# An experts stage whose TensorE program is cut into pages of 254 instructions, with a hinted branch from each page to the next

## The chip, the cores and the metric

One Trainium2 (trn2) chip, one core of it. The time is the device time of one launch in microseconds; the profile is that of one further execution. TensorE is PE, its weight loads are PEld, VectorE is DVE, ScalarE is ACT, GpSimd is POOL and SyncE is SP. A letter q behind an engine means its sequencer, the part that takes instructions one by one, waits for their semaphores and hands them to the engine.

## What is computed

One layer of a diffusion trunk for 1024 latent tokens and 128 context tokens, model width 1024: modulated norm, one input projection, a recurrent mixer beside an attention mixer, an output projection, then a second modulated norm and sixteen experts, and a final norm. The change lies in the experts, which take over half of the time. Each expert chooses its own tokens, 128 of the 1024 and 16 of the 128, so 144 in all:

```python
def expert_choice_ffn(h, router, e_gate, e_up, e_down):
    b, t, _ = h.shape
    cap = EC_FACTOR * t // N_EXPERTS
    aff = jax.nn.softmax(jnp.einsum('btd,de->bte', h, router).astype(jnp.float32), axis=-1)
    gate, idx = lax.top_k(jnp.swapaxes(aff, 1, 2), cap)
    bidx = jnp.arange(b)[:, None, None]
    xe = h[bidx, idx]
    hid = jax.nn.silu(jnp.einsum('becd,edf->becf', xe, e_gate)) * jnp.einsum('becd,edf->becf', xe, e_up)
    ye = jnp.einsum('becf,efd->becd', hid, e_down) * gate[..., None].astype(h.dtype)
    return jnp.zeros_like(h).at[bidx, idx].add(ye)
```

With 16 experts, width 1024 and a hidden width of 2816, the three weights of each expert are 11.5 MB apiece, in f32.

## The kernel before

The kernel runs in stages, each a block in which every engine has its own written-out list of instructions. Nothing schedules them: their order is that of the code. The last stage is `experts` (line 2251 on).

The hidden width is cut into steps of 256 columns. An expert has eleven such steps (`ND`), and all experts together 176 (`N`); a step is called n. For each, SP brings 1 MB of gate weights, 1 MB of up weights (tiles `wgu`, four buffers) and 1 MB of down weights (`wd`, six buffers). SP waits for the semaphores `gu_ps` and `used`, which PE raises when it has used a buffer.

PE computes three kinds of product in a step:

- the gate product by Strassen's scheme (`product`, its matmul on line 2508): seven products of halves in place of eight, 72 columns each (half of the 144 tokens). Some take sums of weights (`wsum`) or of tokens (`xsum`), which DVE makes ahead of time. A step has 56 such matmuls.
- the up product plainly (`up`, line 2516), 32 matmuls of 144 columns.
- the down product (`down`, line 2533), 32 matmuls of 144 columns, for a step some two steps back. It needs `hid`, which ACT and DVE make of gate and up.

The list interleaves them: for each of the seven q, eight gate matmuls, four or six up matmuls and four or six down matmuls, as `due` places them. Between them stand the transposes of an expert's incoming tokens and outgoing rows (`turned`, line 2449), at fixed steps (`between`). The function `mats` returns 1 for each step, so the up product never goes by Strassen, before and after the change.

Each matmul call here works in f32 with a 64-column half of the array (`CS` are the two halves), and becomes four instructions of PE: two weight loads and two matmuls.

PE's waits are written as `pe.wait_ge(sem, value)` ahead of the matmul that needs them: for weights (`g_in`, `d_in`), for the sums (`wsum_ok`), for `hid_ok`, and for the token and output tiles.

All instructions of an engine lie in memory one after another, and its sequencer has them brought by a DMA queue of their own, named instruction in the profile. In the expert stage before, PE's list has no branch: it is one straight run of about 87,000 instructions.

Of the kernel before, what the change touches and what calls it, by code (L numbers as in the profile page):

```python
# [106 lines left out]
class Link:  # L107
# [2142 lines left out]
def experts(K, A):  # L2250
# [6 lines left out]
    nc = K.nc  # L2257
# [4 lines left out]
    WG, WD = 4, 6  # L2262
# [16 lines left out]
    with ctx:  # L2279
# [24 lines left out]
        g_in = [sem(f"gate_up_in{i}") for i in range(WG)]  # L2304
        d_in = [sem(f"down_in{i}") for i in range(WD)]
# [3 lines left out]
        ts_ok, ws_ok, wsum_ok = sem("token_chain"), sem("weight_chain"), sem("weight_sums")  # L2309
# [38 lines left out]
        with nc.Block() as block:  # L2348
# [92 lines left out]

            @block.tensor
            def _(pe):
                def turned(b, out, src, n=P):

                    for c in CS:
                        if c.start < n:
                            c = slice(c.start, min(c.stop, n))
                            last = nc.tensor.matmul(bank[b][c, out], src[:, c], K.ident[:, :], start=True, stop=True)  # L2449
                    return last  # L2450

                def token(e, h):

                    if h == 0:
                        pe.wait_ge(x_in, 16 * e + 16)
                        if e >= 2:
                            pe.wait_ge(s_ok, 2 * e - 2)
                        if e == GROUP[0][1]:
                            pe.wait_ge(xp_ok, 4)
                        for g, (first_e, last_e) in enumerate(GROUP):  # L2460
                            if e == last_e + 1:
                                pe.wait_ge(sp_ok, 2 * g + 2)
                    elif e:
                        pe.wait_ge(xa_ok, e + 1)
                    for k in range(HALF):
                        at = h * HALF + k
                        last = turned(3 if e or h == 0 else 2, slice(k * P, (k + 1) * P), xe[:, at * P:(at + 1) * P])
                    last.then_inc(x_ps if h else xh_ps, 1)

                def prompt_token(g, h):  # L2470

                    if h == 0:
                        pe.wait_ge(xp_in, 16 * g + 16)
                        if g:
                            pe.wait_ge(s_ok, 2 * GROUP[0][1] - 2)
                    elif g:
                        pe.wait_ge(xp_ok, 2 * g + 1)
                    for k in range(HALF):
                        at = h * HALF + k
                        last = turned(3 if g else h, slice(k * P, (k + 1) * P), xp[:, at * P:(at + 1) * P])  # L2480
                    last.then_inc(xp_ps, 1)

                def prompt_output(g, h):

                    if h == 0:
                        pe.wait_ge(yc_ok, GROUP[g][1])
                        pe.wait_ge(xp_ok, 2 * len(GROUP))
                        pe.wait_ge(s_ok, 2 * GROUP[g][1])
                    else:
                        pe.wait_ge(sp_ok, 2 * g + 1)  # L2490
                    n = (GROUP[g][1] - GROUP[g][0]) * CAPP
                    for k in range(HALF):
                        last = turned(3, slice(k * P, (k + 1) * P), ypT[:, h * HALF + k, :], n)
                    last.then_inc(yp_ps, 1)

                def product(n, g, q):

                    s = n % WG
                    x, xs, ws, w = xT[n // ND % 2], xsum[n // ND % 2], wsum[n % 2], wgu[s][:, g, :, :]
                    k1, k2, f1, f2 = slice(0, HALF), slice(HALF, KD), slice(0, P), slice(P, 2 * P)  # L2500
                    t1, t2 = slice(0, HT), slice(HT, TOK)
                    a = (w[:, k1, f1], w[:, k2, f1], ws[:, 1, g, :, :], w[:, k1, f2], ws[:, 0, g, :, :],
                         ws[:, 2, g, :, :], w[:, k2, f2])[q]
                    b = (x[:, k1, t1], x[:, k2, t1], xs[:, 1, :, :], xs[:, 0, :, :], xs[:, 3, :, :], x[:, k2, t2],
                         xs[:, 2, :, :])[q]
                    for k in range(HALF):
                        for c in CS:
                            last = nc.tensor.matmul(bank[4 + 2 * (n % 2) + g][c, q * HT:(q + 1) * HT], a[:, k, c], b[:, k, :],  # L2508
                                                    start=(k == 0), stop=(k == HALF - 1))
                    return last  # L2510

                def up(n, i):

                    f, k = divmod(i, KD)
                    for h, c in enumerate(CS):
                        last = nc.tensor.matmul(bank[5 + 2 * (n % 2)][c, f * TOK:(f + 1) * TOK],  # L2516
                                                wgu[n % WG][:, 1, k, f * P + h * CH:f * P + (h + 1) * CH],
                                                xT[n // ND % 2][:, k, :], start=(k == 0), stop=(k == KD - 1))
                    return last

                def down(i):
                    n, r = divmod(i, UNITS)
                    e, j = divmod(n, ND)
                    b, k = divmod(r, KD)
                    if r == 0:
                        pe.wait_ge(d_in[n % WD], 16 * (n // WD + 1))
                        pe.wait_ge(hid_ok, n + 1)
                        if j == 0 and e:
                            pe.wait_ge(ya_ok, e)
                            pe.wait_ge(yv_ok, e)  # L2530
                    at = (k % PER_BANK) * TOK
                    for h, c in enumerate(CS):
# [14 lines left out]
                def output(e, h):  # L2547

                    if h == 0:
                        pe.wait_ge(ya_ok, e + 1)  # L2550
                        pe.wait_ge(yv_ok, e + 1)
                        if e < LASTE:
                            pe.wait_ge(xv_ok, e + 2)
                    elif e < LASTE:
                        pe.wait_ge(s_ok, 2 * e + 1)
# [4 lines left out]
                def output_last_prompt(k):  # L2560

                    last = nc.tensor.transpose(bank[5 + k // HALF][0:CAPP, (k % HALF) * P:(k % HALF + 1) * P],
                                               yT[:, k, CAP:TOK], K.ident[:, :])
                    if k % HALF == HALF - 1:
                        last.then_inc(yp_ps, 1)
# [18 lines left out]
                for n in range(N):  # L2584
                    e, j = divmod(n, ND)
                    if j == 0:
                        pe.wait_ge(xa_ok, e + 1)
                        pe.wait_ge(xs_ok, e + 1)
                    pe.wait_ge(g_in[n % WG], 32 * (n // WG + 1))
                    if n >= 2:  # L2590
                        pe.wait_ge(hid_ok, n - 1)
                    for q in range(QS):
                        if q == 2:
                            pe.wait_ge(wsum_ok, n + 1)
# [15 lines left out]
                pe.wait_ge(sp_ok, 4)  # L2610
                for k in range(KD):
                    output_last_prompt(k)
                pe.wait_ge(pick_ok, 3)
                for h in range(2):
                    pe.wait_ge(sp_ok, 2 * len(GROUP) + h + 1)
# [353 lines left out]
```

## Time and profile before

| | us |
|---|---|
| median of 3 runs | 3576.46 |
| lowest and highest | 3574.88, 3576.95 |
| the profiled execution | 3584.47 |
| its span, first to last instruction | 3582.8 |
| busy: PE | 3368.4 |
| busy: PEld | 2935.0 |
| busy: DVE | 1666.8 |
| busy: ACT | 754.6 |
| busy: POOL | 386.5 |

Times inside the trace count from the start of the span. The expert stage begins near 1496 us and reaches almost to the end. A busy time counts the time in which at least one instruction of the group ran; matmuls overlap, so the mean of one is longer than its share of the pace. An idle time stands with what ended it; "issue" means nothing that the profile shows.

### The profile page before, as it was taken

What the parts mean: (1) busy time and instruction counts of PE and PEld (TensorE: products, weight loads), DVE (VectorE), ACT (ScalarE), POOL (GpSimd) and SP (SyncE); (2) the same over time, 40 slices, a digit from 0 to 9 for tenths busy, and PEclk for the clock granted to TensorE, in tenths of its full rate; (3) what the DMA queues carried; (4) which work ended last, traced back from release to release, by engine and by line L of the source; (5) the groups of instructions that cost most, each with busy time, mean ns of one, the idle gap of its engine ahead of it and who ended that gap; (6) DMA issues with size and microseconds to landing.
All of it is one profiled execution on the core that took longest, in us unless ns stands there. A gap on an engine that the chain in (4) does not pass through costs nothing.

```text
span 3582.8 us, 137200 instructions
## 1 busy us (share of the span) xinstructions
PE 3368.4 (94%) x63906; PEld 2935.0 (82%) x63906; DVE 1666.8 (47%) x3890; ACT 754.6 (21%) x1815; POOL 386.5 (11%) x536
## 2 busy tenths in 40 slices
PE   7989889898999998399999999999999999999998
PEld 3575767667455545399999999999999999999998
DVE  4556667575344434644344434334343343443444
ACT  3434344343244433000000000000000000000002
POOL 0141514333211000000000000000001000000001
PEclk9999999999999998699999999999999999999999
DMA  8200000000311113498787888887888878887885
GB/s 356 72 5 9 18 10 17 5 20 5 98 33 32 43 60 106 150 346 279 277 288 275 279 288 277 279 286 270 280 282 272 292 276 275 288 275 279 285 281 209
DMA packets 500295, 669.90 MB, mean 187 GB/s; under 512 B 31598, under 2 KB 438406, under 8 KB 496654
## 3 DMA queue, kind: packets, MB, share of 16 engines
q1 hardware_dynamic: 494030, 641.74, 51.0%
q0 software_dynamic: 5520, 19.34, 2.6%
q8 instruction: 502, 8.22, 0.9%
q14 instruction: 67, 0.55, 0.0%
q10 hardware_dynamic: 176, 0.05, 0.0%
HBM read 631.68 MB, written 28.30 MB: 184 GB/s over the span
## 4 chain that ended last, share of the span: by engine, by line
PE 57%; SPq 1%; DVE 0%; DMA 0%; issue 0%; ACT 0%; DVEq 0%
PE banks L2533 19%; PE banks L2516 19%; PE banks L2508 17%; PE banks L2449 2%; DMA e_wgu<-in_e_up 0%; SPq L2360 0%; SPq L2366 0%; SPq L2359 0%; SPq L2363 0%; DVE e_wd L2812 0%; DVE e_wgu L2812 0%; DVE e_wgu L2881 0%; DVE e_xe L2870 0%; ACT e_xp L2648 0%; ACT e_xT L2648 0%
## 5 line engine op out<-in xcount | busy, mean ns | idle before, releaser
L2516 PE MATMUL banks<-e_xT,e_wgu 128*64 128x144 f32 x11264 | 948.0, 286 | 0.0
L2533 PE MATMUL banks<-e_hid,e_wd 128*64 128x144 f32 x11264 | 939.3, 286 | 0.7 <-DVE e_hid L2762 0.7
L2533 PEld LDWEIGHTS banks<-e_hid,e_wd 128*64 128x64 f32 x11264 | 761.8, 137 | 1.3 <-issue 1.2
L2516 PEld LDWEIGHTS banks<-e_xT,e_wgu 128*64 128x64 f32 x11264 | 690.2, 137 | 0.0
L2743 DVE TENSOR_TENSOR e_gu<-e_first,banks 128x144 f32<-128x144 f32 x176 | 53.4, 304 | 965.8 <-ACT e_first L2629 886.5
L2629 ACT ACTIVATE e_first<-banks 128x72 f32<-128x72 f32 x176 | 40.7, 231 | 1503.4 <-PE banks L2516 1503.4
L2508 PE MATMUL banks<-e_xT,e_wgu 128*64 128x72 f32 x5632 | 250.4, 227 | 4.6 <-issue 3.4
L2508 PE MATMUL banks<-e_xsum,e_wsum 128*64 128x72 f32 x5632 | 249.7, 226 | 1.0 <-issue 1.0
L2508 PE MATMUL banks<-e_xsum,e_wgu 128*64 128x72 f32 x5632 | 249.9, 226 | 0.0
L2508 PEld LDWEIGHTS banks<-e_xT,e_wgu 128*64 128x64 f32 x5632 | 240.0, 137 | 5.0 <-issue 5.0
L2508 PEld LDWEIGHTS banks<-e_xsum,e_wgu 128*64 128x64 f32 x5632 | 239.5, 137 | 0.2 <-issue 0.2
L2508 PEld LDWEIGHTS banks<-e_xsum,e_wsum 128*64 128x64 f32 x5632 | 238.5, 137 | 1.1 <-issue 1.1
L606 PE MATMUL banks<-hT_x,wblk 128*128 128x512 f32 (+1 forms) x624 | 212.4, 495 | 0.0
L606 PEld LDWEIGHTS banks<-hT_x,wblk 128*128 128x128 f32 x624 | 102.5, 192 | 100.0 <-issue 98.4
L1398 DVE TENSOR_TENSOR r_TW<-r_TW,banks 128x256 f32<-128x256 f32 (+1 forms) x360 | 129.5, 392 | 80.7 <-PE banks L830 76.5
L2431 POOL DMA_INDIRECT scratch_ffn<-e_ye,idx x15 | 23.8, 1584 | 1210.2 <-DVE e_ye L2783 1210.2
L809 PE MATMUL banks<-r_TW,r_M 64*64 64x64 f32 x2880 | 123.0, 228 | 28.1 <-ACT r_TW L1069 18.0
L1377 DVE TENSOR_TENSOR r_X<-banks,level 128x128 f32<-128x128 f32 x360 | 98.2, 290 | 104.2 <-PE banks L809 100.3
L830 PE MATMUL banks<-r_TW,r_X 64*64 64x64 f32 x2880 | 122.0, 220 | 10.0 <-DVE r_X L1377 4.8
L809 PEld LDWEIGHTS banks<-r_TW,r_M 64*64 64x64 f32 x2880 | 97.0, 133 | 38.2 <-ACT r_TW L1069 22.9
L1639 PE MATMUL banks<-hT_x,wblk 128*128 128x512 f32 (+1 forms) x336 | 122.4, 501 | 2.7 <-PEq L103 2.7
L2508 PE MATMUL banks<-e_xT,e_wsum 128*64 128x72 f32 x2816 | 125.0, 226 | 0.0
(403 smaller groups left out, 4939.0 us busy)
## 6 DMA issues: line engine op xcount, KB each, us to landing
e_wgu<-in_e_gate SPq DMA_DIRECT2D x176, 1024.0 KB, 5.3
e_wgu<-in_e_up SPq DMA_DIRECT2D x176, 1024.0 KB, 8.5
e_wd<-in_e_down SPq DMA_DIRECT2D x176, 1024.0 KB
h_wmod<-in_w_mod SPq DMA_DIRECT2D x24, 1024.0 KB, 15.6
wblk<-in_w_in SPq DMA_DIRECT2D x22, 512.0 KB, 15.2
h_x<-in_x_sample SPq DMA_DIRECT2D x8, 512.0 KB, 6.9
wo<-in_w_out SPq DMA_DIRECT2D x2, 2048.0 KB, 10.9
scratch_ffn<-hT_x SPq DMA_DIRECT2D x8, 512.0 KB, 5.2
```

The source lines that it names most:

```text
L606: last = nc.tensor.matmul(bank[first + c][:, 0:n], wblk[buf][:, kc, :], K.hT[:, kc, at:at + n], start=(kc == 0), stop=(kc == KD - 1))
L809: last = nc.tensor.matmul(bank[4 + d][HS[h], i * CH:(i + 1) * CH], M[g % 3][f, d, i, 0, 0:CH], TW[g % 2][f, d, 0, i, :], start=True, stop= ...
L830: last = nc.tensor.matmul(bank[6 if d else 4][hs, at:at + CH], X[hs, d, i, :], TW[g % 2][hs, d, 1, i, :], start=True, stop=True)
L1377: V.tensor_tensor(X[:, d, :, :], bank[4 + d][:, 0:P].rearrange("p (i t) -> p i t", t=CH), K.level[:, d, lev, :].unsqueeze(1).broadcast_to( ...
L1398: V.tensor_tensor(tw, tw, both, ALU.add).then_inc(tw_ok, 1)
L1639: last = nc.tensor.matmul(piece_bank(p, n)[:, 0:m], wblk[b][:, kc, :], K.hT[:, kc, at:at + m], start=(kc == 0), stop=(kc == KD - 1))
L2449: last = nc.tensor.matmul(bank[b][c, out], src[:, c], K.ident[:, :], start=True, stop=True)
L2508: last = nc.tensor.matmul(bank[4 + 2 * (n % 2) + g][c, q * HT:(q + 1) * HT], a[:, k, c], b[:, k, :], start=(k == 0), stop=(k == HALF - 1))
L2516: last = nc.tensor.matmul(bank[5 + 2 * (n % 2)][c, f * TOK:(f + 1) * TOK], wgu[n % WG][:, 1, k, f * P + h * CH:f * P + (h + 1) * CH], xT[n ...
L2533: last = nc.tensor.matmul(bank[k // PER_BANK][c, at:at + TOK], wd[n % WD][:, b, k * P + h * CH:k * P + (h + 1) * CH], hid[n % 2][:, b, :], ...
L2629: nc.scalar.activation(first[:, 0:m, :], K.psum[:, b:b + m, 0:HT], ACT.Copy).then_inc(first_ok, 1)
L2743: V.tensor_tensor(gu[:, 0:m, 0:4:3, :], first[:, 0:m, :].unsqueeze(2).broadcast_to([P, m, 2, HT]), blocks(1, 2), ALU.add).then_inc(mix_ok, 1)
```

## The change

A class `Pages` is new. It first asks for an address on a border of 256 instructions (`addr_align`) and branches there. From then on `take(slots)` is called ahead of each wait (1 slot), each pair of matmul calls (8) and each transpose or last matmul (4). If the slots do not fit into 254, it ends the page with a branch to the next one, which begins with a prefetch hint that names the branch at its own end. Hint, up to 254 slots and branch make up to 256 instructions. In the experts' PE program all `pe.wait_ge` calls go by a helper `wait` that takes a slot first.

```diff
+class Pages:
+    SLOTS = 254
+
+    def __init__(self, nc, eng, name):
+        self.nc, self.eng, self.name, self.pages, self.used = nc, eng, name, 0, 0
+        eng.addr_align(256, offset=0, max_nops=0)
+        eng.br(name + "0")
+        nc.switch_bb(name + "0")
+        self.hint = eng.mark_branch_hint_location()
+
+    def take(self, slots):
+
+        if self.used + slots > self.SLOTS:
+            self.pages, self.used = self.pages + 1, 0
+            self.eng.br(self.name + str(self.pages)).branch_hint(self.hint)
+            self.nc.switch_bb(self.name + str(self.pages))
+            self.hint = self.eng.mark_branch_hint_location()
+        self.used += slots
...
             def _(pe):
+                pages = Pages(nc, pe, "e_page")
+
+                def wait(sem, value):
+                    pages.take(1)
+                    pe.wait_ge(sem, value)
...
                     for k in range(HALF):
+                        pages.take(8)
                         for c in CS:
                             last = nc.tensor.matmul(bank[4 + 2 * (n % 2) + g][c, q * HT:(q + 1) * HT], a[:, k, c], b[:, k, :],
                                                     start=(k == 0), stop=(k == HALF - 1))
...
-                    pe.wait_ge(g_in[n % WG], 32 * (n // WG + 1))
+                    wait(g_in[n % WG], 32 * (n // WG + 1))
```

The built program holds 350 such branches and hints on PE, and its matmuls stand in the same order as before. Two places show it. The first is PE's entry into the expert stage, with the transposes of the first tokens (`e_xe`, `e_xp`) and the first gate and up matmuls of step 0. Before:

```order
L2442 UNCONDITIONAL_BRANCH
L2449 MATMUL banks<-ident,e_xe 64x128 x16
L2449 MATMUL banks<-ident,e_xp 64x128 x16
L2508 MATMUL banks<-e_xT0,e_wgu0 64x72 x8
L2516 MATMUL banks<-e_xT0,e_wgu0 64x144 x4
```

Now:

```order
L2464 UNCONDITIONAL_BRANCH
L137 ISA
L138 UNCONDITIONAL_BRANCH
L140 BRANCH_PREFETCH_HINT
L2478 MATMUL banks<-ident,e_xe 64x128 x16
L2478 MATMUL banks<-ident,e_xp 64x128 x16
L2538 MATMUL banks<-e_xT0,e_wgu0 64x72 x8
L2547 MATMUL banks<-e_xT0,e_wgu0 64x144 x4
```

The request for the border (ISA), a branch to it and the first hint stand ahead of the transposes; the lines of the kernel moved by 29 to 32.

The second place is PE's list a little later, from the gate product with summed weights (`e_wsum1`) of step 1 to the first up matmuls of step 2. Before:

```order
L2508 MATMUL banks<-e_xsum0,e_wsum1 64x72 x8
L2516 MATMUL banks<-e_xT0,e_wgu1 64x144 x4
L2508 MATMUL banks<-e_xT0,e_wsum1 64x72 x8
L2516 MATMUL banks<-e_xT0,e_wgu1 64x144 x4
L2508 MATMUL banks<-e_xsum0,e_wgu1 64x72 x8
L2516 MATMUL banks<-e_xT0,e_wgu1 64x144 x6
L2508 MATMUL banks<-e_xT0,e_wgu2 64x72 x8
L2516 MATMUL banks<-e_xT0,e_wgu2 64x144 x4
```

Now:

```order
L2538 MATMUL banks<-e_xsum0,e_wsum1 64x72 x8
L2547 MATMUL banks<-e_xT0,e_wgu1 64x144 x4
L2538 MATMUL banks<-e_xT0,e_wsum1 64x72 x4
L146 UNCONDITIONAL_BRANCH
L148 BRANCH_PREFETCH_HINT
L2538 MATMUL banks<-e_xT0,e_wsum1 64x72 x4
L2547 MATMUL banks<-e_xT0,e_wgu1 64x144 x4
L2538 MATMUL banks<-e_xsum0,e_wgu1 64x72 x8
L2547 MATMUL banks<-e_xT0,e_wgu1 64x144 x6
L2538 MATMUL banks<-e_xT0,e_wgu2 64x72 x8
L2547 MATMUL banks<-e_xT0,e_wgu2 64x144 x4
```

A branch and a hint stand within a group of eight gate matmuls; nothing else moved.

## Rows read from the trace of the kernel before

**Rows 1.** The page: busy times, the instruction queue, the chain by engine and line.
```profile
PE 3368.4 (94%) x63906; PEld 2935.0 (82%) x63906; DVE 1666.8 (47%) x3890; ACT 754.6 (21%) x1815; POOL 386.5 (11%) x536
...
q8 instruction: 502, 8.22, 0.9%
...
PE 57%; SPq 1%; DVE 0%; DMA 0%; issue 0%; ACT 0%; DVEq 0%
PE banks L2533 19%; PE banks L2516 19%; PE banks L2508 17%; PE banks L2449 2%; DMA e_wgu<-in_e_up 0%; SPq L2360 0%; SPq L2366 0%; SPq L2359 0%; SPq L2363 0%; DVE e_wd L2812 0%; DVE e_wgu L2812 0%; DVE e_wgu L2881 0%; DVE e_xe L2870 0%; ACT e_xp L2648 0%; ACT e_xT L2648 0%
```

**Rows 2.** The page's costliest groups: busy us, mean ns | idle before, what ended it.
```profile
L2516 PE MATMUL banks<-e_xT,e_wgu 128*64 128x144 f32 x11264 | 948.0, 286 | 0.0
L2533 PE MATMUL banks<-e_hid,e_wd 128*64 128x144 f32 x11264 | 939.3, 286 | 0.7 <-DVE e_hid L2762 0.7
...
L2629 ACT ACTIVATE e_first<-banks 128x72 f32<-128x72 f32 x176 | 40.7, 231 | 1503.4 <-PE banks L2516 1503.4
...
L2508 PEld LDWEIGHTS banks<-e_xT,e_wgu 128*64 128x64 f32 x5632 | 240.0, 137 | 5.0 <-issue 5.0
```

**Rows 3.** PE by window: length, busy us, matmuls, granted clock, DMA share, GB/s.
```profile
1530.00:2700.00 1170.00, 1170.00 (x24662) 1.00 0.82 285
2700.00:2760.00 60.00, 58.98 (x1231) 1.00 0.82 269
2760.00:3520.00 760.00, 760.00 (x16032) 1.00 0.82 281
```

**Rows 4.** All waits of PE and PEld, 1530 to 3560: total us, times, longest.
```profile
PE banks L2508 <- issue: 1.0, 1, 1.0
...
PEld banks L2508 <- issue: 1.3, 2, 1.1
PEld banks L2533 <- issue: 0.3, 1, 0.3
```

**Rows 5.** Timeline of PE's matmuls near 2710: start, us, line, count [idle before].
```profile
2709.84 0.66 PE L2508 MATMUL banks<-e_xsum,e_wsum 128*64 128x72 f32 x15
2711.48 0.28 PE L2508 MATMUL banks<-e_xsum,e_wsum 128*64 128x72 f32 x1 [0.98 <-issue]
2711.48 0.76 PE L2516 MATMUL banks<-e_xT,e_wgu 128*64 128x144 f32 x8
```

**Rows 6.** Timeline of PE's matmuls near 2400, an ordinary stretch.
```profile
2400.55 0.70 PE L2508 MATMUL banks<-e_xsum,e_wsum 128*64 128x72 f32 x16
2401.05 0.69 PE L2516 MATMUL banks<-e_xT,e_wgu 128*64 128x144 f32 x8
```

**Rows 7.** Records of L2591 from 2391 to 2400, and the loads' timeline there.
```profile
L2591 PEldq EVENT_SEMAPHORE  x1: 51/51/51, 2396.2 to 2396.2; - x1
...
2396.73 0.54 PEld L2533 LDWEIGHTS banks<-e_hid,e_wd 128*64 128x64 f32 x8
2397.22 0.39 PEld L2508 LDWEIGHTS banks<-e_xT,e_wgu 128*64 128x64 f32 x7
```

**Rows 8.** Records of L2190: duration ns min/median/max, first and last start.
```profile
L2190 POOLq COMPARE_BRANCH  x1: 33/33/33, 1446.2 to 1446.2; - x1
L2190 POOLq DRAIN  x1: 34/34/34, 1446.3 to 1446.3; - x1
L2190 SPq COMPARE_BRANCH  x1: 33/33/33, 1455.2 to 1455.2; - x1
L2190 SPq DRAIN  x1: 7/7/7, 1455.4 to 1455.4; - x1
L2190 PEldq DRAIN  x1: 687/687/687, 1484.3 to 1484.3; - x1
L2190 DVEq COMPARE_BRANCH  x1: 53/53/53, 1486.0 to 1486.0; - x1
L2190 DVEq DRAIN  x1: 10/10/10, 1486.2 to 1486.2; - x1
L2190 SPq EVENT_SEMAPHORE  x1: 17/17/17, 1486.3 to 1486.3; - x1
L2190 ACTq EVENT_SEMAPHORE  x1: 17/17/17, 1486.4 to 1486.4; - x1
L2190 PEldq EVENT_SEMAPHORE  x1: 51/51/51, 1486.4 to 1486.4; - x1
L2190 DVEq EVENT_SEMAPHORE  x1: 21/21/21, 1486.4 to 1486.4; - x1
```

**Rows 9.** DMA queues from 1550 to 3500 (packets, MB, share), a gather's landing, SyncE's longest wait.
```profile
q1 hardware_dynamic: 393671, 527.03, 76.3%
q0 software_dynamic: 4608, 16.32, 4.3%
q8 instruction: 323, 5.29, 1.0%
...
e_xe<-scratch_h2d,idx POOLq DMA_INDIRECT x14, 4.4
...
SPq L2359 <- PE banks L2516: 1467.9, 168, 10.0
```

**Rows 10.** PE's wait at the stage's start, near 1496.
```profile
PE banks L2449 <- DMA e_xe<-scratch_h2d,idx: 10.6, 1, 10.6
```

More of the change, by code:

```diff
@@ L2448, in turned @@
                             c = slice(c.start, min(c.stop, n))
+                            pages.take(4)
                             last = nc.tensor.matmul(bank[b][c, out], src[:, c], K.ident[:, :], start=True, stop=True)
@@ L2454, in token @@
                     if h == 0:
-                        pe.wait_ge(x_in, 16 * e + 16)
+                        wait(x_in, 16 * e + 16)
                         if e >= 2:
-                            pe.wait_ge(s_ok, 2 * e - 2)
+                            wait(s_ok, 2 * e - 2)
                         if e == GROUP[0][1]:
-                            pe.wait_ge(xp_ok, 4)
+                            wait(xp_ok, 4)
                         for g, (first_e, last_e) in enumerate(GROUP):
                             if e == last_e + 1:
-                                pe.wait_ge(sp_ok, 2 * g + 2)
+                                wait(sp_ok, 2 * g + 2)
                     elif e:
-                        pe.wait_ge(xa_ok, e + 1)
+                        wait(xa_ok, e + 1)
                     for k in range(HALF):
@@ L2472, in prompt_token @@
                     if h == 0:
-                        pe.wait_ge(xp_in, 16 * g + 16)
+                        wait(xp_in, 16 * g + 16)
                         if g:
-                            pe.wait_ge(s_ok, 2 * GROUP[0][1] - 2)
+                            wait(s_ok, 2 * GROUP[0][1] - 2)
                     elif g:
-                        pe.wait_ge(xp_ok, 2 * g + 1)
+                        wait(xp_ok, 2 * g + 1)
                     for k in range(HALF):
@@ L2485, in prompt_output @@
                     if h == 0:
-                        pe.wait_ge(yc_ok, GROUP[g][1])
-                        pe.wait_ge(xp_ok, 2 * len(GROUP))
-                        pe.wait_ge(s_ok, 2 * GROUP[g][1])
+                        wait(yc_ok, GROUP[g][1])
+                        wait(xp_ok, 2 * len(GROUP))
+                        wait(s_ok, 2 * GROUP[g][1])
                     else:
-                        pe.wait_ge(sp_ok, 2 * g + 1)
+                        wait(sp_ok, 2 * g + 1)
                     n = (GROUP[g][1] - GROUP[g][0]) * CAPP
@@ L2514, in up @@
                     f, k = divmod(i, KD)
+                    pages.take(8)
                     for h, c in enumerate(CS):
@@ L2525, in down @@
                     if r == 0:
-                        pe.wait_ge(d_in[n % WD], 16 * (n // WD + 1))
-                        pe.wait_ge(hid_ok, n + 1)
+                        wait(d_in[n % WD], 16 * (n // WD + 1))
+                        wait(hid_ok, n + 1)
                         if j == 0 and e:
-                            pe.wait_ge(ya_ok, e)
-                            pe.wait_ge(yv_ok, e)
+                            wait(ya_ok, e)
+                            wait(yv_ok, e)
                     at = (k % PER_BANK) * TOK
+                    pages.take(8)
                     for h, c in enumerate(CS):
@@ L2549, in output @@
                     if h == 0:
-                        pe.wait_ge(ya_ok, e + 1)
-                        pe.wait_ge(yv_ok, e + 1)
+                        wait(ya_ok, e + 1)
+                        wait(yv_ok, e + 1)
                         if e < LASTE:
-                            pe.wait_ge(xv_ok, e + 2)
+                            wait(xv_ok, e + 2)
                     elif e < LASTE:
-                        pe.wait_ge(s_ok, 2 * e + 1)
+                        wait(s_ok, 2 * e + 1)
                     for k in range(HALF):
@@ L2560, in output_last_prompt @@
                 def output_last_prompt(k):
+                    pages.take(4)
                     last = nc.tensor.transpose(bank[5 + k // HALF][0:CAPP, (k % HALF) * P:(k % HALF + 1) * P],
@@ L2586, in _ @@
                     if j == 0:
-                        pe.wait_ge(xa_ok, e + 1)
-                        pe.wait_ge(xs_ok, e + 1)
-                    pe.wait_ge(g_in[n % WG], 32 * (n // WG + 1))
+                        wait(xa_ok, e + 1)
+                        wait(xs_ok, e + 1)
+                    wait(g_in[n % WG], 32 * (n // WG + 1))
                     if n >= 2:
-                        pe.wait_ge(hid_ok, n - 1)
+                        wait(hid_ok, n - 1)
                     for q in range(QS):
                         if q == 2:
-                            pe.wait_ge(wsum_ok, n + 1)
+                            wait(wsum_ok, n + 1)
                         last = product(n, 0, q)
@@ L2609, in _ @@
                     output(NE - 1, h)
-                pe.wait_ge(sp_ok, 4)
+                wait(sp_ok, 4)
                 for k in range(KD):
                     output_last_prompt(k)
-                pe.wait_ge(pick_ok, 3)
+                wait(pick_ok, 3)
                 for h in range(2):
-                    pe.wait_ge(sp_ok, 2 * len(GROUP) + h + 1)
+                    wait(sp_ok, 2 * len(GROUP) + h + 1)
+                    pages.take(4)
                     nc.tensor.matmul(bank[h][:, :], pick[:, :], yp[0:CAPP, h * 512:(h + 1) * 512],
```

## The prediction

> **What bounds the kernel now.** I read the views in this order: shares of the page, chain, busy time by window, waits, two short timelines, the sequencer's own records, DMA queues.
>
> The page puts TensorE (PE) first, at 94% of the span, and the chain that ended last lies on PE for 57% of it, 55% in three lines of the expert stage (19%, 19%, 17%) [rows 1]. The reader is to see what kind of bound this is. The matmuls of the up and down products (L2516, L2533) have no idle time ahead of them worth a figure, and ScalarE, which takes their results, sat 1503.4 us waiting for them [rows 2]. [...] So the array itself is the bound. The list of all PE waits between 1530 and 3560 holds one entry, 1.0 us; its weight loads (PEld) add the same event and two of 0.2 to 0.3 us [rows 4]. All are put down to "issue": nothing the profile follows was missing.
>
> The timeline shows the 1.0 us event: in the middle of one group of 16 gate matmuls PE runs dry, and goes on with the sixteenth [rows 5]. No semaphore stands there, so I read it as a block of the program that came late. The program comes by a DMA queue of its own: 502 packets, 8.22 MB [rows 1], 16.4 KB each; set against PE's 2 x 63906 = 127,812 loads and matmuls and some 900 waits that is one packet per 256 instructions. From 1550 to 3500 there are 323 such packets, one per 6.0 us, and only this one fetch came clearly late. That is all that better fetching can win: 1.0 + 0.3 + 0.3 = **1.6 us**, 0.04% of the time. The DMA side has room as well: SyncE, which issues the weight transfers, waited 1467.9 us for PE to free their buffers [rows 9].
>
> **The change part by part.**
>
> *The work itself.* The matmuls, loads and waits are the same and in the same order. Other engines get nothing. Cost nothing; a cover is not needed.
>
> *350 branches and 350 hints.* They are handled by PE's sequencer, which runs ahead of the array. How far: the wait of L2591 was taken at 2396.2, while the first load that stands behind it started at 2397.22 [rows 7]. That is a lead of 1.0 us, 2397.22 - 2396.2. A branch is free as long as it, and the hint behind it, take less than that, and as long as the lead is won back before the next page ends. No PE branch is in the trace. The nearest rows are three taken branches of other engines: 33, 33 and 53 ns, the next record 0.1 to 0.2 us later [rows 8]. PE's sequencer is slower in such things: a wait is 51 ns on it, 17 on ScalarE and SyncE, 21 on VectorE [rows 8], at most three times. Estimated from these rows: 3 x 0.2 = 0.6 us for a branch, and the hint at most the same as a wait, 0.05 us: 0.65 us, under the 1.0. Winning it back: PE executes a page in (3560 - 1496) / 350 = 5.9 us. The densest stretch, 16 gate matmuls with their 16 loads, takes 0.50 us (2400.55 to 2401.05) [rows 6], so the sequencer issues an instruction in 15.6 ns or less; a page of some 251 then takes it 3.9 us or less, and 2.0 us are over for 0.65. Value taken: 0. Bounds: below 0 there is nothing to win, since a branch does no work; above, if the lead were not there, 350 x 0.2 = 70 us by the branch rows as they stand.
>
> *Where the lead is short.* A branch that follows a wait which was really waited for finds no lead. Rows 4 hold no such wait between 1530 and 3560; at a handful of places the lead will be shorter than 1 us. I put 0.5 us on them.
>
> *The pages as such.* Hint, up to 254 slots and branch, never split within a pair of matmuls: pages come out at 245 to 255 instructions, 350 of them, where the same instructions without hints and branches (87,174, counted in the program) filled 340.5 blocks of 256. About 10 more fetches: at 0.97 us of one DMA engine each (1.0% of 16 x 1950 us, over 323 packets [rows 9]) that is 10 us of 16 x 2064: nothing.
>
> *The jump onto the border at the start.* PE waits 10.6 us there for the gather of the first tokens [rows 10]; a jump, even one into a block that has to be fetched (4.4 us for a gather by DMA to land, [rows 9]), lies under it. Without that cover it would be 4.4 us, once.
>
> *The late fetch.* Whether hints bring pages earlier is not shown by any row. Between 0 and 1.6 us of gain; I take 1.0.
>
> **Sum.** The profiled execution took 3584.5 us (span 3582.8 and 1.7 around it). 3584.5 - 1.0 + 0.5 = 3584.0. It lies 8.0 above the median of the runs shown (3576.46), so on their scale 3576.0. A measurement of this kernel can tell about 0.2% (7 us) from no change, and this is 0.01%.
>
> [...] Rows 5 show what a page costs that is not there when the sequencer wants it: 1.0 us of PE, after the lead is used up. [...]
>
> **Rivals.**
>
> *1. Each branch waits for its page (slower, 0.09).* The mechanism: a taken branch does not find the block that was fetched ahead, at each of the 350 page ends. It decides as soon as the page takes longer than the lead of 1.0 us to come. Price of one: at least the 1.0 us of rows 5, where a fetch was under way; at most a whole round, 4.4 us as for the gather, less the lead: 3.4. Over 350: +350 to +1190 us. Nearest the middle, 2 us: +700, **4276 us**. For it: no branch on PE in the trace. Against: in rows 4 blocks fetched ahead come in time some 320 times of 323, and the target of each branch is just that next block.
>
> *2. A branch lets the array's queue run empty (slower, 0.11).* Then the lead is lost 350 times, and each page starts with a load that nothing covers, 137 ns [rows 2], and perhaps with the 0.2 us of the branch: 0.14 to 0.4 us, +48 to +140 us, middle **3666 us**. For: a drain on PE at the end of the stage before took 687 ns [rows 8], so its sequencer can wait for the array. Against: ordinary waits pass ahead of the array by 1 us [rows 7], and a branch needs nothing of it.
>
> *3. The hint fetches each page a second time (slower, 0.05).* If the packets are spread, 350 x 0.97 us over 16 engines is 21 us each: nothing. If they all sit on one engine, that one has the mean of the data queues, 80.6%, plus 16 x 1.0% = 97% [rows 9], and 16% more puts it at 113%: the weights become the bound, 0.13 x 2064 = +270 us, **3845 us**. It decides from the 3% that are left. Against: no row shows any page fetched twice or on which engine it goes.
>
> *4. The change does nothing on the chip, or less than said (inside the forecast).* Back-to-back pages are in program order anyway; with branches free or gone, the time stays.
>
> *5. A visible gain (0.03).* Over 7 us would have to come from the array's own pace, 24.66 thousand matmuls in 1170 us [rows 3]; nothing in the change touches it. 3565 us.
>
> **How the numbers follow.** Forecast, all hidden: 0.70, with its own range 3570 to 3583. Slower: 0.09 + 0.11 + 0.05 + 0.02 for places where the lead is short more often than I think: 0.27. Faster 0.03. The range must take in part of the second rival to hold 8 in 10: it reaches from 3570 to 3650. Rivals 1 and 3 stay outside, and the upper end of 2.
>
> **What would show it.** Right: PE busy for whole windows again, its wait list within a few us, records of branches and hints at 350 each, the wait and the load behind it still about 1 us apart, instruction packets near 512. Rival 1: "issue" waits ahead of PE 350 times, each over 1 us, 5.9 us of work apart. Rival 2: 350 waits of 0.1 to 0.4 us. Rival 3: over 800 instruction packets, and PE waiting for e_wgu or e_wd. The late fetch at 2710 gone or not tells what hints do. The forecast is wrong if a branch costs the sequencer over 1.0 us, or over 2.0 together with its page's other losses.

## Result: the time, and the profile after

The changed kernel took 3584.8 us (median of 15 runs) against 3577.5 for the kernel before (15 runs): a ratio of 1.0020, 95% interval 1.0012 to 1.0028. So it is slower, by 7 us in that comparison. Two later ones gave 1.0007 (0.9998 to 1.0017), which does not exclude 1, and 1.0013 (1.0001 to 1.0026). The change costs some 0.07 to 0.2%, where I had forecast a gain of 0.5 us, too small to be told from none.

The bound is the same as before. These rows of the page answer to [rows 1, 2]:

```profile
PE 3376.5 (94%) x63906; PEld 2941.6 (82%) x63906; DVE 1666.4 (47%) x3890; ACT 754.1 (21%) x1815; POOL 386.9 (11%) x536
...
q8 instruction: 513, 8.40, 0.9%
...
PE banks L2547 19%; PE banks L2565 19%; PE banks L2538 17%; PE banks L2478 2%; DMA e_xe<-scratch_h2d,idx 0%; DVE e_wd L2846 0%; DVE e_wgu L2846 0%; DVE e_wgu L2915 0%; DVE e_xe L2904 0%; ACT e_xp L2682 0%; ACT e_xT L2682 0%; DVE e_ye L2817 0%; DVE e_yT L2803 0%; DVE e_tm L2788 0%; ACT e_sg L2667 0%
...
L2547 PE MATMUL banks<-e_xT,e_wgu 128*64 128x144 f32 x11264 | 909.8, 286 | 0.4 <-issue 0.3
L2565 PE MATMUL banks<-e_hid,e_wd 128*64 128x144 f32 x11264 | 900.5, 286 | 0.8 <-DVE e_hid L2796 0.7
```

The chain has the same three lines with the same shares. 513 instruction packets came in place of 502: nine or ten for the pages that are not full, one for the move onto a border. No page was fetched twice.

The windows, with the columns of [rows 3], show PE no longer quite without gaps:

```profile
1530.00:2700.00 1170.00, 1169.78 (x24636) 1.00 0.82 283
2700.00:2760.00 60.00, 59.95 (x1262) 1.00 0.86 283
2760.00:3520.00 760.00, 759.29 (x15993) 1.00 0.81 280
```

The waits of the weight loads, 1530 to 3540, in total, times and longest, answer to [rows 4]:

```profile
PEld banks L2538 <- issue: 1.7, 6, 0.5
PEld banks L2547 <- issue: 0.9, 2, 0.6
PEld banks L2565 <- issue: 0.4, 1, 0.4
```

Such an idle time occurs nine times with 3.0 us together, against three times with 1.6 before. From here on such an idle time of the weight loads with no releaser is called a stop. The shortest that the view counts are some 0.15 us long; shorter ones are not in it.

PE's sequencer now has records of its own for the turn, that is, the taken branch from one page to the next (duration in ns as minimum, median and maximum, then the start of the first and last):

```profile
L146 PEldq COMPARE_BRANCH  x350: 297/383/1305, 1503.4 to 3563.0; - x175
L148 PEldq BRANCH_PREFETCH_HINT  x349: 31/36/36, 1503.8 to 3553.5; - x175
```

Half of the turns take up to 0.38 us, and the hint takes 0.04. But 18 turns take over 0.7 us, the longest 1.3. What that one does, the records and the timeline of the loads at 2804.5 show:

```profile
L146 PEldq COMPARE_BRANCH  x1: 1305/1305/1305, 2804.5 to 2804.5; - x1
```

```profile
2804.96 0.52 PEld L2565 LDWEIGHTS banks<-e_hid,e_wd 128*64 128x64 f32 x8
2805.93 0.58 PEld L2538 LDWEIGHTS banks<-e_xT,e_wgu 128*64 128x64 f32 x16 [0.46 <-issue]
```

The branch began at 2804.5 and took 1.3 us. The loads lived on what had been issued until 2805.47, a lead of 1.0 us as in [rows 7], and then stood still for 0.46 us.

That its block was late can be read from the instruction packets, whose starts and durations the trace holds one by one. All 18 turns over 0.7 us end 1.35 to 1.52 us after the end of the last packet before them, that is, they end when the block is there. Every turn under 0.42 us begins at least 0.97 us after that packet's end. And each of the nine stops ends 0.14 to 0.15 us after such a long turn. In the three other traces of the changed kernel all 36 stops follow a turn of 0.65 us or more in the same way, by 0.14 to 0.19 us. So the stops are late blocks, and nothing else.

For the comparisons below I use the length of the expert stage in a profile: from the first gate matmul to the start of the last expert's outgoing transposes. It is 2060.4 us in the kernel before and 2062.4 us in the changed one. First the two rows of the kernel before, then those of the changed one:

```profile
1505.38 1.23 PE L2508 MATMUL banks<-e_xT,e_wgu 128*64 128x72 f32 x16 [3.37 <-issue]
...
3565.79 1.97 PE L2449 MATMUL banks<-ident,e_yT 128*64 128x128 f32 x32 [1.16 <-DVE e_yT L2769]
```

```profile
1500.47 1.23 PE L2538 MATMUL banks<-e_xT,e_wgu 128*64 128x72 f32 x16 [3.37 <-issue]
...
3562.91 1.97 PE L2478 MATMUL banks<-ident,e_yT 128*64 128x128 f32 x32 [1.16 <-DVE e_yT L2803]
```

The profiled span fell all the same, from 3582.8 to 3579.9, because this time the stages ahead, which the change does not touch, ended 4.9 us sooner. One span is a poor judge of a few us; the stage is a better one.

### The profile page after: what moved, and what is told of

Same layout as the page of the kernel before. It is cut to its first block, busy times and chain, and to the rows that moved or that the text cites. A ratio compares the mean times of both kernels' runs of the same rounds, so it can differ in the third digit from the quotient of the medians.

```text
span 3579.9 us, 137901 instructions
## 1 busy us (share of the span) xinstructions
PE 3376.5 (94%) x63906; PEld 2941.6 (82%) x63906; DVE 1666.4 (47%) x3890; ACT 754.1 (21%) x1815; POOL 386.9 (11%) x536
## 4 chain that ended last, share of the span: by engine, by line
PE 58%; DVE 0%; issue 0%; DMA 0%; ACT 0%; DVEq 0%; POOLq 0%
PE banks L2547 19%; PE banks L2565 19%; PE banks L2538 17%; PE banks L2478 2%; DMA e_xe<-scratch_h2d,idx 0%; DVE e_wd L2846 0%; DVE e_wgu L2846 0%; DVE e_wgu L2915 0%; DVE e_xe L2904 0%; ACT e_xp L2682 0%; ACT e_xT L2682 0%; DVE e_ye L2817 0%; DVE e_yT L2803 0%; DVE e_tm L2788 0%; ACT e_sg L2667 0%
## 5 line engine op out<-in xcount | busy, mean ns | idle before, releaser
L2547 PE MATMUL banks<-e_xT,e_wgu 128*64 128x144 f32 x11264 | 909.8, 286 | 0.4 <-issue 0.3
L2565 PE MATMUL banks<-e_hid,e_wd 128*64 128x144 f32 x11264 | 900.5, 286 | 0.8 <-DVE e_hid L2796 0.7
L2565 PEld LDWEIGHTS banks<-e_hid,e_wd 128*64 128x64 f32 x11264 | 722.6, 137 | 1.6 <-issue 1.3
L2547 PEld LDWEIGHTS banks<-e_xT,e_wgu 128*64 128x64 f32 x11264 | 651.4, 137 | 1.1 <-issue 1.0
L2538 PE MATMUL banks<-e_xT,e_wgu 128*64 128x72 f32 x5632 | 239.4, 227 | 3.6 <-issue 3.6
L2538 PE MATMUL banks<-e_xsum,e_wgu 128*64 128x72 f32 x5632 | 238.4, 226 | 0.0
L2538 PEld LDWEIGHTS banks<-e_xT,e_wgu 128*64 128x64 f32 x5632 | 228.9, 138 | 4.0 <-issue 4.0
L2538 PEld LDWEIGHTS banks<-e_xsum,e_wgu 128*64 128x64 f32 x5632 | 228.2, 137 | 0.0
L628 PE MATMUL banks<-hT_x,wblk 128*128 128x512 f32 (+1 forms) x624 | 212.4, 495 | 0.0
L2744 DVE TENSOR_TENSOR e_wsum<-e_wgu 128x512 f32<-128x512 f32 x176 | 120.5, 684 | 8.9 <-DMA e_wgu<-in_e_up 8.9
L2759 DVE TENSOR_TENSOR e_wsum<-e_wgu,e_wsum 128x512 f32<-128x512 f32 x176 | 121.7, 691 | 5.6
```

Of the source, the lines that this page charges most:

```text
L628: last = nc.tensor.matmul(bank[first + c][:, 0:n], wblk[buf][:, kc, :], K.hT[:, kc, at:at + n], start=(kc == 0), stop=(kc == KD - 1))
L2744: V.tensor_tensor(weight_sum(n, 0), a11, a21, ALU.subtract).then_inc(ws_ok, 1)
L2759: V.tensor_tensor(weight_sum(n, 2), a12, weight_sum(n, 1), ALU.subtract).then_inc(wsum_ok, 1)
```

## Experiments

All of them do the whole computation. Only branches, hints and waits of PE in the expert stage differ. The stops are those from 1530 to 3540. "At borders" means that the branch leads onto the first instruction of a 256-instruction block. Where a kernel ran once, its time stands in place of a ratio.

| kernel | turns at borders | hints | turn, median ns | stops: times, us | stage us | ratio (95%) |
|---|---|---|---|---|---|---|
| before | 0 | 0 | - | 3, 1.6 | 2060.4 | |
| before_again | 0 | 0 | - | 1, 0.2 | 2059.7 | 0.9998 (0.9989 to 1.0007) |
| border_only | 0 | 1st only | - | 1, 0.2 | 2060.5 | 1.0002 (0.9993 to 1.0012) |
| branch_no_hint | 16 of 350 | 0 | 170 | 2, 1.3 | 2061.3 | 0.9998 (0.9985 to 1.0010) |
| waits_mid_block | 0 | 0 | - | 8, 2.2 | 2061.8 | 1.0006 (0.9996 to 1.0016) |
| pages_510 | 173 | 173 | 316 | 4, 3.6 | 2063.3 | 1.0006 (0.9997 to 1.0016) |
| changed | 350 | 350 | 383 | 9, 3.0 | 2062.4 | 1.0020 (1.0012 to 1.0028) |
| after_again | 350 | 350 | 387 | 13, 4.6 | 2065.0 | 1.0007 (0.9998 to 1.0017) |
| after_third | 350 | 350 | 383 | 13, 4.7 | 2064.9 | one run, 3577.8 us |
| after_fourth | 350 | 350 | 387 | 10, 3.0 | 2063.3 | 1.0013 (1.0001 to 1.0026) |
| border_turn_no_hint | 350 | 0 | 378 | 11, 4.5 | 2063.7 | 1.0008 (0.9999 to 1.0017) |
| hint_late | 350 | 350 | 392 | 11, 3.7 | 2063.9 | one run, 3587.1 us |
| hint_2_ahead | 350 | 350 | 394 | 22, 8.9 | 2069.0 | 1.0025 (1.0015 to 1.0036) |
| hint_2_again | 350 | 350 | 394 | 13, 6.5 | 2067.2 | one run, 3584.5 us |
| pages_126 | about 360 of 722 | 722 | 255 | 20, 8.2 | 2068.8 | 1.0017 (1.0008 to 1.0026) |
| waits_at_border | 0 | 0 | - | 77, 29.4 | 2098.4 | 1.0112 (1.0097 to 1.0128) |

**The changed kernel again, and the kernel before again.** No edit.

> The changed kernel once more, for a second look at its late pages. Theory L (a page turn takes PE's sequencer about 0.45 us of its 1.0 us lead, so that instruction blocks that come late now show on PE): again 10 to 20 stops of PE of 0.1 to 0.6 us in the expert stage, 3 to 5 us together, ratio to before 1.001 to 1.003. Theory T (each of the 350 turns costs PE itself some 20 ns): no stops of that size needed, the same ratio. Theory O (the time is lost outside of the expert stage): expert stage within 1 us of before, ratio the same.

> The changed kernel, a third look at its trace: 15 to 30 branches over 700 ns, expert stage 2 to 5 us longer than that of the kernel before.

> The changed kernel, measured again beside these: ratio to before 1.000 to 1.002, expert stage 2062 to 2066 us.

> The kernel before, once more, as a measure of how far two runs of one kernel lie apart and how many late blocks its trace has: ratio 1.000, 2 to 5 stops of 0.2 to 1.2 us in the expert stage, about 2 us together.

The stage of the changed kernel took 2062.4, 2065.0, 2064.9 and 2063.3 us, mean 2063.9; without pages (before, before_again, border_only) it took 2060.4, 2059.7 and 2060.5, mean 2060.2. The difference of 3.7 us is 0.10% of the kernel, and the four lie apart from the three. It is in the stage, so Theory O falls. The single time of after_third, 3577.8 us, lies below the median before of 3578.4, which shows how little one time tells here. The stops sum to 3.0 to 4.7 us in place of 0.2 to 1.6, about 3 us more, and so account for most of the difference; short stops that this view leaves out may hold the rest.

**Only the border.**

```diff
-        if self.used + slots > self.SLOTS:
+        if False:
```

> Only the move of the expert stage's PE program onto a border of 256, and no further pages, branches or hints but the first. Theories L and T: 1.000 against before, late fetches as few as before (2 to 5). Theory O, if the border or the jump onto it costs: 1.002.

Stage 2060.5, one stop: neither the border nor the jump onto it costs anything that can be seen.

**Half as many turns.**

```diff
-    SLOTS = 254
+    SLOTS = 510
```

> Pages of 510 slots: a branch with its hint only at every second border, 173 in place of 350; the other borders are crossed in a straight line. Theory L: half of the late pages go, 5 to 10 stops, ratio near 1.001. Theory T: half of the loss, ratio 1.001. Theory O: ratio 1.002 as the changed kernel.

Four stops, one of them of 2.4 us, and a stage of 2063.3. Theory L had 5 to 10. The number lies between those without turns and those with 350, as it says, but the sum does not, and two of the four stand at borders that no branch crosses, the one of 2.4 us among them. At 1.0006 with an interval of 0.0019 the ratio tells nothing.

**Turns without a hint, in two forms.** In the first, the branch carries a fulfilled wait in place of the hint:

```diff
-            self.eng.br(self.name + str(self.pages)).branch_hint(self.hint)
+            self.eng.wait_ge(self.true, 16)
+            self.eng.br(self.name + str(self.pages))
...
+                pages.true = x_in
```

> The same pages and 350 branches on the borders, but without any prefetch hint; each branch instead carries a wait that has long been fulfilled. Theory H (the hint is what has the next block there in time): each branch waits for its block, over 1 us of PE lost at each of 350, +350 us or more. Theory L: the next block is fetched ahead anyway, the hint does nothing; block fetches still start 0.5 to 4.4 us after the turn, ratio as the changed kernel, 1.001 to 1.003, with slightly fewer late pages since a turn is some 0.1 us shorter.

```profile
L147 PEldq COMPARE_BRANCH  x350: 163/170/318, 1503.6 to 3562.0; - x175
```

This one was less clean than I had meant. It brought 505 instruction packets, where the changed kernel's full blocks took 513, so its pages were not laid onto borders, and its turns fell anywhere in a block; 16 of them took about 0.3 us and lie next to a border. Read as what it was, it says: 334 turns off the borders take 0.17 us each and cost nothing visible (stage 2061.3, two stops, ratio 0.9998). Theory T, a price per turn on PE itself, falls with it. So the second form asks for each border explicitly:

```diff
-            self.eng.br(self.name + str(self.pages)).branch_hint(self.hint)
+            self.eng.addr_align(256, offset=0, max_nops=0)
+            self.eng.br(self.name + str(self.pages))
```

> 350 pages on borders of 256 as in the changed kernel, each ended by a request for the next border, which becomes a branch over the padding, and no hint at all. Theory L (a turn at the border takes the lead just where the next block may be late): a turn of 0.2 to 0.4 us, late pages above before's 3 to 5 but at most those of the changed kernel (18 and 24 slow branches), 8 to 24; ratio 1.0005 to 1.002. Theory H' (the hint itself makes blocks late): as before, 3 to 5 late, ratio 1.000.

```profile
L146 PEldq COMPARE_BRANCH  x350: 292/378/2177, 1506.5 to 3567.4; - x175
```

```profile
PEld banks L2566 <- issue: 2.2, 4, 1.4
PEld banks L2539 <- issue: 1.6, 5, 0.4
PEld banks L2548 <- issue: 0.7, 2, 0.5
```

With 350 turns on borders and no hint, the turns take as long (378 ns), and there are as many stops (11, 4.5 us) as in the changed kernel. So at a border the hint does nothing that can be seen, for or against: the next block is fetched anyway, and as late. Theory H and Theory H' fall.

**Hints at other places.** One page earlier, and 41 to 49 slots ahead of the branch:

```diff
+        self.next = eng.mark_branch_hint_location()
...
-            self.hint = self.eng.mark_branch_hint_location()
+            self.hint, self.next = self.next, self.eng.mark_branch_hint_location()
```

```diff
-        self.hint = eng.mark_branch_hint_location()
+        self.hint = None
...
+        if self.used >= 206 and not self.hint:
+            self.hint = self.eng.mark_branch_hint_location()
         if self.used + slots > self.SLOTS:
...
-            self.hint = self.eng.mark_branch_hint_location()
+            self.hint = None
```

> As the changed kernel, but each hint stands a whole page earlier: at the top of a page it names the branch at the end of the next one, so the block after the next could be fetched a page sooner. Theory P (hints start fetches): blocks come a page early, each branch takes its short time of 300 to 310 ns, no late pages, ratio 0.999 to 1.000. Theory L with hints that do nothing: fetch starts and late pages as in the changed kernel, ratio 1.001 to 1.003.

> The kernel with hints one page earlier, a second look at its trace, beside the changed kernel on the same chip: if its 32 slow branches were chance, 15 to 25 now; if an early hint delays a block's fetch, 30 or more again and the median start of the fetch after the turn over 3.4 us.

> The changed kernel with its 350 hints at slot 206 or a little behind it, 41 to 49 slots ahead of the branch at the border, in place of the page's top. Theory S (as the kernel with pages of 190 suggests, a hint that is taken shortly ahead of a border upsets the fetch of the block behind it): stops of 2 to 5 us at most borders, +500 to +1200 us. Theory N (hints do nothing on their own, and it was something else in the pages of 190): as the changed kernel, 3576 to 3592 us.

Neither brought a block in sooner. The first instruction packet after a turn starts a median of 3.6 us behind it in the changed kernel, and likewise with late hints, with early ones and with none (border_turn_no_hint). A late hint changed nothing (stage 2063.9). The early hints had stages of 2069.0 and 2067.2 us, longer than any of the changed kernel's, and 22 and 13 stops with 8.9 and 6.5 us. Theory P falls. Why an early hint makes it worse is open: its branches took 10 ns longer, which is too little.

**The lead, tested without any branch.** The page class is replaced by one that counts the real slots and puts four extra wait instructions, long fulfilled, either right behind each border or into the middle of each block. (In the trace of waits_at_border such an instruction holds two waits, and the last wait goes with the weight load behind them, so nine make four, at 328 of the 346 borders; at the others they stand as five or six.) The lines shown leave out how plain waits are counted.

```diff
...
+        if (self.slot + 256 - self.at) // 256 > self.block:
+            self.block = (self.slot + 256 - self.at) // 256
+            if self.block > 1:
+                for _ in range(9):
+                    self.eng.wait_ge(self.sem, 16)
+                self.pending += 9
+        self.slot += slots + max(self.pending, 1) // 2
+        self.pending = 0
```

> No branch and no hint: the straight program of before, moved onto a border once, with four extra wait instructions (on a semaphore long raised) in slots 0 to 8 behind each of 346 block borders, together about 0.44 us of the sequencer, as much as a turn. Theory L (what costs is that the sequencer's lead is spent at the border, where the next block may be late): late stops as in the changed kernel, weight loads idle with no releaser some 9 to 13 times, 3 to 5 us together; expert stage from the first gate matmul to the last transposes 2062 to 2066 us against 2060. Theory B (the branch or its place does it): as before, 0 to 3 stops, stage 2060 us.

> The same four extra waits, 345 times, but in the middle of each block (slots 128 to 136). Theory L: the lead is won back over the 120 slots that are left (9 ns each, 1.1 us for 0.44), so 0 to 4 stops and a stage of 2060 to 2061 us. If merely adding 1380 instructions costs (Theory T), both kernels lose alike.

The waits of the weight loads, first of the kernel with the waits at the borders:

```profile
PEld banks L2549 <- issue: 9.6, 23, 1.7
PEld banks L2567 <- issue: 8.6, 22, 0.9
PEld banks L2540 <- issue: 8.3, 27, 0.6
PEld banks L2480 <- issue: 2.9, 5, 0.8
```

and of the one with the waits in the middle:

```profile
PEld banks L2549 <- issue: 1.1, 3, 0.4
PEld banks L2540 <- issue: 0.7, 4, 0.2
PEld banks L2567 <- issue: 0.4, 1, 0.4
```

The same instructions, and as many of them: the stage is 38 us longer where they stand behind the borders, 1.6 us where they stand in the middle. The middle is not quite free: I had expected 0 to 4 stops and 2060 to 2061 us, and it has 8 stops and 2061.8. No branch and no hint is needed for late blocks to show; sequencer time spent at the border is enough. That much of Theory L is shown. Its size is not: I had expected stops like those of the changed kernel, and got some seven times as many, at 60 borders. The four waits took no longer than a turn (0.3 us from the start of the first to that of the last, and 0.05 for it).

Part of this comes out of where the stops end, counted again from the end of the last instruction packet. The 15 stops of the five kernels that cross late borders without a turn there (before, before_again, border_only, branch_no_hint, waits_mid_block) end a median of 1.34 us after it, the 45 of the changed kernel 1.56, the 11 of border_turn_no_hint 1.48, and the 77 with waits at the borders 1.81. So when the block is late, a turn delays the first load by only 0.1 to 0.2 us, less than its own 0.38, as if the branch ran while the block comes. The waits run once the block is there (no first one starts sooner than 1.22 us after the packet's end), and delay it by 0.47 us, no less than their own time. This explains why they are dearer than a turn; whether it explains all of the factor is not shown.

**Other page sizes.**

```diff
-    SLOTS = 254
+    SLOTS = 126   (pages_126), 190 (pages_190), 30 (pages_30)
```

> Pages of 126 slots: 722 branches with hints in place of 350, every second one within its block. Theory L (the turn takes lead, and only a late block shows): the added turns lie in the middle of blocks that are there, 0.4 us each, won back before the border in 1.4 us of slack; late pages 10 to 25, ratio 1.001 to 1.004. Theory T (each turn costs PE some 20 ns): 722 x 0.02 = 14 us, ratio 1.004.

> Pages of 190 slots with their hints, 471 turns, none moved onto a border, so that three of four lie well inside a block and the borders are crossed in a straight line. Theory L: the lead is won back before most borders; late stops 4 to 12, ratio 1.000 to 1.001. Theory H': 471 hints, at least as many late blocks as the changed kernel, 20 to 40, ratio 1.001 to 1.003. Theory T (20 ns per turn): +9 us, ratio 1.0026.

> Pages of 30 slots: 3596 branches with hints. It measures the price of a turn itself: a page of some 25 instructions takes the array 0.59 us; the sequencer needs about 25 x 0.0145 = 0.36 us and then the turn, 0.38 + 0.06 + 0.04 + 0.05 = 0.5 us, so it becomes the bound at 0.86 us: +0.27 x 3596 = +970 us. If a turn took no more than 0.2 us of the sequencer, the time would stay within 30 us of before.

With pages of 126 about half of the 722 turns still lie on borders, and the stage takes 2068.8 us, 4 to 6 us more than the changed kernel. With pages of 190, which I had expected to be the harmless case, the kernel took 4358 us, 1.218 times the time before. The price was not in most of the turns, which take 181 ns:

```profile
L146 PEldq COMPARE_BRANCH  x471: 176/181/3527, 1502.2 to 4343.9; - x157
```

It stood at the borders. From 1500 to 3560, less than three quarters of the stage in this kernel, PE waited 159 times, up to 5.2 us:

```profile
PE banks L2538 <- issue: 197.6, 76, 5.2
PE banks L2565 <- issue: 93.8, 42, 5.2
PE banks L2547 <- issue: 92.0, 37, 5.0
PE banks L2478 <- issue: 8.3, 4, 3.7
```

One of them in the timeline of PE, and the windows around it (length, busy, matmuls, granted clock, DMA share, GB/s):

```profile
2009.53 0.29 PE L2538 MATMUL banks<-e_xsum,e_wgu 128*64 128x72 f32 x4
2014.21 0.99 PE L2538 MATMUL banks<-e_xsum,e_wgu 128*64 128x72 f32 x12 [4.39 <-issue]
2014.99 1.66 PE L2547 MATMUL banks<-e_xT,e_wgu 128*64 128x144 f32 x12
```

```profile
2014.20:2020.20 6.00, 5.99 (x70) 0.55 0.03 11
2020.20:2023.00 2.80, 2.80 (x64) 1.00 0.00 0
```

PE stood for 4.4 us, and after it worked for some 6 us at a granted clock of 0.55, which is mostly the lower of the two levels in this trace, 1.00 and 0.50. The second part of the price is thus the clock: over the whole stage it was 0.92, and PE was busy for 2310 us there, some 250 more than the stage of before takes in all:

```profile
1500.00:4346.00 2846.00, 2310.37 (x43291) 0.92 0.59 204
```

I laid the program's slots beside the trace, with pages moved up to a border where they ended within 16 slots of one. By that layout, and by no other distance that was tried, every one of the 207 stops of over 0.5 us from 1530 to 4340 falls on a border: 197 on the 315 borders that are crossed in a straight line inside a hinted page, 10 on the 30 that a hinted branch crosses. So blocks that come in time when nothing is hinted (branch_no_hint, before) come on demand here. The distance of the last hint ahead of a straight border counts: at 60 slots or fewer 70 of 71 borders had such a stop, at more about half. That a hint then takes the place of the fetch ahead fits this. It is an inference, and two kernels speak against it as it stands: in hint_late a hint 41 to 49 slots ahead of a border, over which a branch led, did no harm, and in the next one the stops lie at the other kind of border.

Pages of 30 took 4422.8 us in one run, 842 more than before and so near the +970 I had worked out, but for another reason. The turns inside a block took 182 ns, not the 0.5 of the sum; again long stops, up to 5.9 us, made most of it:

```profile
PE banks L2538 <- issue: 248.5, 76, 5.9
PE banks L2565 <- issue: 160.6, 49, 5.4
PE banks L2547 <- issue: 152.7, 45, 5.7
```

By the same layout all 173 stops of over 0.5 us fall on borders, but 170 of them on the 201 that the hinted branch itself crosses, and only 3 on the 178 crossed in a straight line. It is thus not the straight crossing as such that costs. What the two kernels have in common, and pages of 254 and 126 do not, is open.

A number that comes out right is no proof of the working behind it.

## Why the prediction was wrong

*The bound.* Right. PE's array, at a granted clock of 1.00 in the same three windows before and after, no other engine near, and the same rows after.

*What there was to win.* At most 1.6 us, and nothing of it was won. The forecast took 1.0. The hint does not start the fetch of a page earlier: the packet comes 3.6 us after the turn with and without it, and as many pages are late. before_again had 0.2 us of stops in place of 1.6, so even that was partly chance.

*The price of a turn on the sequencer.* Estimated at 0.65 us with the hint from other engines' branches; measured 0.38 for the branch and 0.04 for the hint at a border, 0.17 to 0.18 inside a block. The scale was fair, and the estimate on the high side at a border; inside a block the branch takes three to five times the 33 and 53 ns of the other engines.

*The step that failed* is the one under "350 branches and 350 hints" that says a branch is free as long as it takes less than the lead: "Value taken: 0". The lead was measured rightly, 1.0 us, and nothing in the runs speaks against its being won back inside a page. What I missed is that the lead already had a use at just these places. A block that comes up to 1 us late was covered by it, unseen; my rows 4 showed only the few that came later still. In the trace of the changed kernel 8 of the 18 late turns, of 0.77 to 0.98 us, have no stop behind them; the seven of over 1 us all have one. The turn stands at the border, at the one moment when the block behind it may be late, and 0.1 to 0.2 us of it come out of the same 1.0 on top of the lateness. So of 350 borders some 9 to 13 show instead of 1 to 3. I had asked how often the lead would be short after a real wait, and put 0.5 us on it, where the runs have 3.7 us in the stage. The waits in the middle and at the border, 1.6 against 38 us, show that the place decides far more than the number.

*The sum.* 3576.0 was forecast, 0.5 below the kernel before, and 3584.8 measured, 7 above it. It lies inside the wide range, 3570 to 3650, and just outside the range of 3570 to 3583 given for the forecast itself. The chance of 0.27 for slower was not small, but none of the three mechanisms behind its bulk is what happened. Nearest comes the 0.02 for places where the lead is short more often than I thought, and that stood there without a mechanism.

*The rivals.* Rival 1, each branch waits for its page: this happened at a few per cent of the turns, not at all of them. Its price of one, 1.0 to 3.4 us, was too high for these, 0.2 to 0.6 each, as the packet had landed before each of the 18 long turns even began. Pages of 190 show what it can be, up to 5.2 us, with a granted clock of 0.55 for 6 us after one of 4.4. Rival 2, the queue runs empty at each branch: no; PE ran on through 0.97 us of the late branch at 2804.5. Rival 3, a second fetch: no, 513 packets.

*The next block.* A taken branch to the very next block, on its border, found that block fetched ahead, or all but there, at most turns, with a hint (changed kernel, median 383 ns) and without (border_turn_no_hint, 378). No run has a turn that leads farther on.

*What stays open.* The lead explains that late blocks show at all. It explains that waits behind the border are dearer than a turn, but not for certain the whole 38 us, and not the 3 to 5 us more of hints a page ahead. What decides when the fetch of a block starts is not settled, nor what exactly a hint does to the fetch ahead in pages of 190 and 30.

## What to carry to other kernels

Cover that looks idle may be in use: before spending a sequencer's lead of 1 us on "free" instructions, ask what else happens at that very place. Extra sequencer work (turns, fulfilled waits) was cheaper here in the middle of a 256-instruction block than at its border (four waits in each: 1.6 us against 38 in the stage); but a straight program that has 1.6 us of fetch stops in 2060 needs no paging. If branch hints are used, the length of a page has to be tried out: one or two pages to a block cost 0.2% at most, pages of 190 and of 30 cost 22 and 24%.

## What I had not expected of the hardware

- Hints in pages of 190 were far dearer than the late blocks of pages of 254, 22% against 0.2% at most: with 471 of them there were 207 stops of 0.5 to over 5 us, and the granted clock of the stage was 0.92. Stretches of 3 to 13 us at the lower level, 0.50, 107 of them, add up to 477 us.
- A taken branch on PE took its sequencer 0.17 us inside a block (branch_no_hint) and 0.30 to 0.38 at a border (changed kernel, shortest and median), with nothing late.
- A block was ready for the sequencer only some 1.4 us after the recorded end of its instruction packet: all 18 long turns of the changed kernel end there, 1.35 to 1.52 us after it.
- Four fulfilled waits in each of some 346 blocks cost 1.6 us in the middle and 38 us right behind the border, ten times what a branch of the same length costs there (3.7 us).
